# One part of the modulation at a time: 4 KB rows of w_ada, all of layer 2's parts on TensorE, and the ends of the gather pipeline re-cut

## The chip, the cores and the metric

The kernel runs on one core of one Trainium2 chip. The metric is the device time of that core in microseconds (us). MB is 10^6 bytes and KB in the profile is 1024 bytes.

## What is computed

Two layers of a post-norm decoder trunk, for 256 positions of width 1024, in float32. The vector `c` gives, through `w_ada` (1024 x 6144 for each layer), six modulation parts of 1024 values for each layer:

```
cs = silu(c)
for l in range(2):
    mod = cs @ w_ada[l] + b_ada[l]
    sh1, sc1, gt1, sh2, sc2, gt2 = split(mod, 6)
    h = x * (1 + sc1) + sh1
    proj = h @ w_in[l]                    # 1024 x 1440
    mix = concat(o_mla, o_conv, o_swa) @ w_o[l]
    x = layer_norm(ALPHA * x + (1 + gt1) * mix, g_ln1[l], b_ln1[l])
    h = x * (1 + sc2) + sh2
    q = h @ w_pq[l]                       # 8 heads, two halves of 128
    # 16 best of 128 x 128 experts per head and position, from sub_keys[l]
    y = sum over picks of gate * gelu(h . u_tab[e]) * v_tab[e]
    x = layer_norm(ALPHA * x + (1 + gt2) * y, g_ln2[l], b_ln2[l])
```

The last step reads one row of 4 KB from `u_tab` and one from `v_tab` for each of 256 positions, 8 heads and 16 picks in both layers.

## The kernel before, in words

The work after the start-up is a pipeline over 32 turns (`TURNS`): 4 blocks of 128 positions (two layers, two blocks each) by 8 heads. In turn g the 16 picks of one head are handled, and with pick number n = 16 g + k go two gathers of 128 rows of 4 KB each (0.524 MB): `gather_u` (line 697) and `gather_v` (line 709), both issued by GpSimd as indirect DMAs, u ahead of v by 20. U rows lie in the first six places of `ring` (`UR = 6`), v rows in the other eight (`VR = 8`). VectorE multiplies a u row by the block's h and sums it (`product`, line 1305); ScalarE takes the gelu; VectorE makes the coefficients and, after TensorE has turned them (`turn_coef`, line 1748), the matrices `place`; TensorE weighs the v rows in pairs into the banks Y (`weigh`, line 1765). VectorE also picks the experts of a turn in eight parts (`picks`, lines 1243 to 1288), each part behind a product of the turn before. TensorE makes the queries of two heads in one round (`query_products`, line 1705, 512 columns), and the scores of one head (lines 1719 and 1729).

All other work is put between these by slots. A slot is one pick; each job is a generator that yields the slot at which its next step is due, and on each engine, SyncE's DMA queue included, `in_slot_order` sorts the steps by slot, equal slots in the order of the jobs. Each engine works its steps in that order, so one that waits holds up all behind it. `BASE[0] = -140` is where the mixing of the first block begins.

The start-up is the modulation and the mixing (attention, convolution, projections; TensorE, ScalarE and VectorE) of the first block. `w_ada` is taken in chunks of 512 columns, 12 for each layer. A chunk is loaded in two halves of 1 MiB (`ada_load`, line 529), with rows of 2 KB, into places that later hold gathered rows (ring), output weights (wo) or input weights (win). For layer 1 TensorE multiplies a chunk with the vector c in 8 matmuls, which are 16 instructions of 128 x 512, four column groups of the array at a time (`products_of`, line 1400); ScalarE copies the bank out (line 755), and 4 matmuls by a column of ones turn it into columns (line 1415). VectorE adds the bias. For layer 2 the first seven chunks (`ADDED = 7`) are multiplied and summed by VectorE instead, 8 operations each (`summed`, lines 510 and 515), and TensorE only turns the sums (line 1434); chunks 7 to 11 are multiplied by TensorE (line 1400 into bank y, copied by line 765). GpSimd starts the gathers once the ring's places are read, and starts those of v once all 12 chunks are turned (`mod_sums`).

The mixing of a block: inputs turned (line 1457), modulated (793), 1024 x 1440 projection (1469), heads and convolution side by side (1515 to 1592, taps 1643 with diagonals made by ScalarE, 940), exponentials of the scores (880), gate spread out (1380), output projection (1611), norm, turned again (1389), modulated (915). Then the queries.

```
    for c in range(ADA_CHUNKS):               # products, bank copied, turned, kept
        made, copied, turned, kept = ada_slot(c)
            def query_weights():              # SyncE
                        yield TOPK * (last - 3) + 9
                        sp.wait_ge(s["q_half"], last // 2 + 1)
```

## Time and profile before

| what | value |
|---|---|
| median of 3 runs | 1688.05 us (1687.5 to 1688.39) |
| profiled execution, its own time | 1690.93 us |
| its span | 1689.1 us |
| DMA | 662.89 MB, 392 GB/s over the span |
| busy share: TensorE, VectorE, GpSimd, ScalarE | 72%, 63%, 58%, 24% |
| packets of GpSimd's queue (q0) | 148240, 538.63 MB, 80.7% of 16 engines |
| packets of SyncE's queue (q1) | 53378, 123.27 MB, 19.5% |
| chain that ended last | DMA 45%, PE 20%, DVE 17%, POOL 8% |

PE is TensorE, DVE VectorE, ACT ScalarE, POOL GpSimd, SP SyncE. PEclk is the share of TensorE's full clock that was granted (1.00 is 2.4 GHz, 0.50 is 1.2 GHz). A packet carries one row of a transfer. A DMA share a little over 1 in a window means that all 16 engines had packets under way at all times. A timeline's row may merge several instructions; what stands in brackets at its end is the idle time of the engine before it and what ended that.

### The profile page before, as it was taken

How to read it: one execution, taken by the hardware profiler on the slowest of the kernel's cores; microseconds unless marked ns; L12 is line 12 of the kernel's file. 1: busy time of each engine (PE TensorE's matmuls, PEld its weight loads, DVE VectorE, ACT ScalarE, POOL GpSimd, SP SyncE). 2: the span in 40 equal slices, each digit the busy share in tenths (PEclk: the TensorE clock that was granted, in tenths of full speed). 3: DMA queues.
4: the chain of work that ended last, by engine and by line, in shares of the span. 5: the costliest groups of instructions: out<-in, count | busy, mean ns of one | idle time of the engine just before them, and what ended most of it. 6: DMA issues, size and time to landing. Idle time of an engine off the chain costs nothing.

```text
span 1689.1 us, 15654 instructions
## 1 busy us (share of the span) xinstructions
PE 1217.8 (72%) x4762; PEld 495.6 (29%) x4762; DVE 1062.1 (63%) x3052; ACT 411.2 (24%) x984; POOL 980.7 (58%) x1044
## 2 busy tenths in 40 slices
PE   6988847889665768788775668889765657576555
PEld 2475412354221223354221223355211211121111
DVE  0155676587656676576566676676756686677752
ACT  1463210562210021462130112453120021010000
POOL 2000365576656656566566757666766667677763
PEclk8987959999786879999887879999978887787788
DMA  9999999999999999999999999999999999999995
GB/s 364 352 351 345 370 408 408 406 409 388 402 405 409 408 400 403 407 409 397 408 407 410 407 382 392 406 394 339 410 406 409 406 410 406 409 409 409 409 405 222
DMA packets 201700, 662.89 MB, mean 392 GB/s; under 512 B 21458, under 2 KB 21811, under 8 KB 201618
## 3 DMA queue, kind: packets, MB, share of 16 engines
q0 software_dynamic: 148240, 538.63, 80.7%
q1 hardware_dynamic: 53378, 123.27, 19.5%
q8 instruction: 39, 0.64, 0.2%
q14 instruction: 43, 0.35, 0.1%
HBM read 660.78 MB, written 1.05 MB: 392 GB/s over the span
## 4 chain that ended last, share of the span: by engine, by line
DMA 45%; PE 20%; DVE 17%; POOL 8%; issue 6%; ACT 3%; SPq 1%; POOLq 0%; DVEq 0%; ACTq 0%
DMA ring<-in_u_tab,uidx 26%; DMA ring<-in_v_tab,vidx 17%; DVE ring L1305 7%; PE y L1765 6%; POOL ring L697 4%; POOL ring L709 4%; PE qb L1705 3%; PE m L1469 3%; PE m L1643 1%; PE m L1611 1%; DVE junk L1281 1%; DVE eidf L1283 1%; DMA wo<-in_w_ada 1%; DVE junk L1279 1%; PE m L1528 1%
## 5 line engine op out<-in xcount | busy, mean ns | idle before, releaser
L1765 PE MATMUL y<-ring,place 128*32 128x512 f32 x2048 | 627.9, 743 | 386.9 <-DMA ring<-in_v_tab,vidx 347.2
L1305 DVE SCALAR_TENSOR_TENSOR ring<-ring,hp 128x1024 f32<-128x1024 f32 x512 | 619.9, 1216 | 405.0 <-DMA ring<-in_u_tab,uidx 392.2
L697 POOL DMA_INDIRECT ring<-in_u_tab,uidx x512 | 487.4, 952 | 480.9 <-DVE ring L1305 256.9
L709 POOL DMA_INDIRECT ring<-in_v_tab,vidx x512 | 483.4, 944 | 180.1 <-issue 143.2
L1765 PEld LDWEIGHTS y<-ring,place 128*32 128x32 f32 x2048 | 126.7, 123 | 723.3 <-issue 720.4
L1705 PE MATMUL qb<-wpq,hT 128*128 128x512 f32 x256 | 125.9, 634 | 2.5 <-DVE vidx L1326 2.5
L940 ACT ACTIVATE cdiag<-cst,wdT 128x128 f32<-128x128 f32 x248 | 79.2, 391 | 58.9 <-PE m L1643 58.8
L1469 PE MATMUL m<-win,hT 128*128 128x480 f32 x186 | 85.4, 603 | 2.4 <-ACT hT L793 2.4
L1705 PEld LDWEIGHTS qb<-wpq,hT 128*128 128x128 f32 x256 | 48.6, 202 | 80.4 <-issue 80.4
L1643 PE MATMUL m<-cdiag,hc 128*128 128x128 f32 x496 | 70.6, 285 | 0.0
L1643 PEld LDWEIGHTS m<-cdiag,hc 128*128 128x128 f32 x496 | 61.9, 194 | 28.3 <-issue 24.6
L995 ACT ACTIVATE gexp<-best,nbest 128x16 f32<-128x16 f32 x32 | 9.9, 308 | 242.2 <-DVE nbest L1272 242.1
L1611 PE MATMUL m<-wo,hT 128*128 128x512 f32 x112 | 55.5, 622 | 0.0
L982 ACT COPY qT<-qb 128x256 f32<-128x256 f32 x32 | 12.1, 377 | 160.9 <-PE qb L1719 160.9
L1001 ACT ACTIVATE gel<-dots 128x16 f32<-128x16 f32 x32 | 6.9, 216 | 176.5 <-DVE ring L1305 176.4
L1469 PEld LDWEIGHTS m<-win,hT 128*128 128x128 f32 x186 | 36.0, 203 | 46.8 <-issue 46.8
L977 ACT COPY qrow<-qb 128x512 f32<-128x512 f32 x16 | 9.4, 586 | 138.1 <-PE qb L1705 138.1
L1305 DVE DVE_READ_ACCUMULATOR ring<-ring,hp 128x1 f32 x512 | 42.4, 83 | 0.0
L1281 DVE TENSOR_TENSOR junk<-junk,cide 128x432 f32<-128x432 f32 x64 | 39.7, 620 | 2.2
L1283 DVE TENSOR_REDUCE eidf<-junk 128x8 f32<-128x432 f32 x64 | 38.6, 603 | 2.2
L1001 ACT ACT_TABLE_LOAD x31 | 39.8, 1283 | 0.5
L1279 DVE TENSOR_TENSOR junk<-posf,cst 128x432 f32<-128x432 f32 x64 | 38.7, 605 | 0.7
(246 smaller groups left out, 1224.0 us busy)
## 6 DMA issues: line engine op xcount, KB each, us to landing
ring<-in_w_ada SPq DMA_DIRECT2D x34, 1024.0 KB, 12.3
wpq<-in_w_pq SPq DMA_DIRECT2D x28, 1024.0 KB, 13.0
win<-in_w_in SPq DMA_DIRECT2D x31, 720.0 KB, 14.1
wo<-in_w_o SPq DMA_DIRECT2D x20, 512.0 KB, 7.5
win<-in_w_ada SPq DMA_DIRECT2D x8, 1024.0 KB, 13.7
ring<-in_u_tab,uidx POOLq DMA_INDIRECT x512, 13.7
ring<-in_v_tab,vidx POOLq DMA_INDIRECT x512, 13.8
wo<-in_w_ada SPq DMA_DIRECT2D x6, 1024.0 KB, 14.4
```

The lines of the kernel that those rows point to most:

```text
L697: nc.gpsimd.indirect_dma_start(out=ring[:, n % UR, :], out_offset=None, in_=u_flat, in_offset=bass.IndirectOffsetOnAxis(ap=uidx[:, g % 2, ...
L709: nc.gpsimd.indirect_dma_start(out=ring[:, UR + n % VR, :], out_offset=None, in_=v_flat, in_offset=bass.IndirectOffsetOnAxis(ap=vidx[:, g ...
L940: f(cdiag[:, q % DIAGS, :], ident, ACT.Copy, scale=wdT[:, n, 1 + k:2 + k]).then_inc(s["diag_ready"], 1)
L1279: chain(v.tensor_tensor(eq, each(posf[:, cut], NCAND), over(iota_row, TOPK // 2), ALU.is_equal))
L1281: chain(v.tensor_tensor(eq, eq, over(cide[:, :], TOPK // 2), ALU.mult))
L1283: chain(v.tensor_reduce(eidf[:, cut], eq, AX.X, ALU.add))
L1305: v.scalar_tensor_tensor(ring[:, n % UR, :], ring[:, n % UR, :], 1.0, HP[:, :], ALU.mult, ALU.mult, accum_out=dots[:, g % 2, k:k + 1]).the ...
L1469: e = mm(banks[n][:, 0:PROJ_N], hT[:, k, cut], win_w[slot][:, n * PROJ_N:(n + 1) * PROJ_N], start=k == 0, stop=k == KC - 1)
L1611: e = mm(banks[n][:, :], hT[:, k, cut], wo_w[slot][:, n * 512:(n + 1) * 512], start=j == 0, stop=j == KC - 1)
L1643: mm(conv[:, n * P:(n + 1) * P], hc[:, n, k:k + P], cdiag[:, q % DIAGS, :], start=False, stop=False).then_inc(s["diag_used"], 1)
L1705: e = mm(Q_BANK[:, :], hT[:, k, t * P:(t + 1) * P], wpq_w[k // 4][:, k % 4, :], start=k == 0, stop=k == KC - 1)
L1765: e = mm(Y[n][lo:lo + QUAD, :], place[:, g % 2, run_of(k), :], ring[:, UR + (g * TOPK + k) % VR, n * 512:(n + 1) * 512], start=g % PH == 0 ...
```

## The change

Of `w_ada` a whole part of 1024 columns is taken at a time. It is loaded in four quarters of 1 MiB (two blocks of 128 rows each), so a row in memory is 4 KB, and TensorE multiplies a part in 16 matmuls (32 instructions of 128 x 512), both halves of the columns side by side; four matmuls by two columns turn it. VectorE's sums for layer 2 are gone: all six parts are multiplied by TensorE, at the slots of the new `SECOND_SLOT`, and copied by ScalarE into the matrices' room. The order of all loads follows (`ADA_ORDER`), the last part of layer 1 among them. The queries of turns 0 and 1 are made in rounds of their own, 256 columns wide; the second pair's query weights wait for turn 1's round. At the end of the pipeline the last 20 gathers of v take the places of u rows as well (`V_PLACES`). Operations for the convolutions are as before.

```diff
 LAST_SLOT = TURNS * TOPK
-SUMS = 6
-ADDED = 7
-SUM_START = ((34, 0.7), (45.1, 0.18), (46.6, 0.18), (48.1, 0.55), (54.95, 0.4), (58.5, 1.0), (76, 0.1))
-SUM_USED = ((36.9, 39.2), (46.2, 47.05), (47.3, 48.2), (50.5, 52.5), (57.2, 60.5))
-COLUMN_SLOT = (53.36, 53.37, 57.6, 80, 80.1, 80.2, 100.9)
-SECOND_SLOT = {7: -34.5, 8: -33.5, 9: -29, 10: -21, 11: -12}
+SECOND_SLOT = (BASE[0] + 41.5, BASE[0] + 56.9, BASE[0] + 77.5, -35.5, -24, -12)
...
+def query_round(g):
+
+    return g + 1 if g < 2 else g // 2 + 2
+
+
+def in_round(g):
+
+    return g < 2 or g % 2 == 0
+
+
+def round_width(g):
+
+    return 2 * PK if g < 2 else 4 * PK
+
...
+def v_places():
+
+    first = TURNS * TOPK - TOPK - LAG
+    users = {u: [("u_used", n) for n in range(u, TURNS * TOPK, UR)] for u in range(UR)}
+    users.update({UR + v: [] for v in range(VR)})
+    rows_of_u = [(TURNS * TOPK + i) % UR for i in range(UR)]
+    rows_of_v = [UR + (first + i) % VR for i in range(VR)]
+    order = [(rows_of_v if i // 2 % 2 else rows_of_u)[i // 4 * 2 + i % 2] for i in range(2 * UR)] + rows_of_v[UR:]
+    places = []
+    for n in range(TURNS * TOPK):
+        slot = UR + n % VR if n < first else order[(n - first) % len(order)]
+        places.append((slot, users[slot][-1] if users[slot] else None, len(users[slot]) + 1))
+        users[slot].append(("v_used", n))
+    return places
+
+
...
+def ada_slot(part):
+
+    if part == PARTS - 1:
+        return LATE_SLOT[0], LATE_SLOT[1] + 0.7, LATE_SLOT[1] + 1.2, LATE_SLOT[1] + 1.7
+    return tuple(BASE[0] + at for at in ((1, 1.75, 2.25, 3), (3, 3.75, 4.25, 5), (23.2, 23.9, 24.4, 24.9),
+                                         (35.4, 35.8, 38.2, 38.7), (46.5, 47.2, 47.6, 47.95))[part])
 
 
 SK_SLOT = {0: 75, 2: 79}
...
+        ADA_ORDER = (((0, 0), (0, 1, 2, 3)), ((0, 1), (4, 5, 6, 7)), ((0, 2), (0, 1, 2, 3)), ((0, 3), (4, 5, 6, 7)),
+                     ((1, 0), (0, 1, 2, 3)), ((0, 4), (4, 5, 6, 7)), ((1, 1), (0, 1, 2, 3)), ((1, 2), (0, 1, 2, 3)),
+                     ((1, 3), (0, 1, 2, 3)), ((1, 4), (4, 5, 8, 9)), ((1, 5), (10, 3, 4, 5)), ((0, 5), (8, 9, 10, 8)))
...
-                for k in range(4):
-                    ada_load(0, k)
+                for part in range(2):
+                    ada_load(0, part)
                 sp.dma_start(xs[:, :, :], x[0].rearrange("(t p) d -> p t d", p=P)).then_inc(s["x_in"], 16)
                 for k in range(WIN_SLOTS + 1):
                     win_load(0, k)
                 full(sp, ("ad", 0))
-                ada_load(0, 4)
+                ada_load(0, 2, 0, 1)
                 for k in range(WIN_SLOTS + 1, KC):
                     sp.wait_ge(s["win_used"], k - WIN_SLOTS)
                     win_load(0, k)
-                for k in range(5, 8):
-                    full(sp, ("ad", k - 4))
-                    ada_load(0, k)
-                for k in range(2):
-                    yield ada_slot(k + 4)[0] + 0.5
-                    full(sp, ("ad", k + 4))
-                    ada_load(1, k)
-                for k in range(8, 10):
-                    yield ada_slot(k - 2)[0] + 0.5
-                    full(sp, ("ad", k - 2))
-                    ada_load(0, k)
-                yield BASE[0] + 56.5
+                ada_load(0, 2, 2, 3)
+                full(sp, ("ad", 1))
+                ada_load(0, 3)
+                yield ada_slot(2)[0] + 0.5
+                full(sp, ("ad", 2))
+                ada_load(1, 0)
+                yield ada_slot(3)[0] + 0.5
+                full(sp, ("ad", 3))
+                ada_load(0, 4)
+                yield BASE[0] + 47.2
                 for half in range(2):
                     wpq_load(0, 0, half)
             def chunks_in_win():
                 yield -62
                 full(sp, ("sk3", 0))
-                ada_load(1, 8)
-                ada_load(1, 11, 0)
-                yield SECOND_SLOT[8] + 0.1
-                sp.wait_ge(s["mod_full"], 8 - ADDED + 1)
-                ada_load(1, 11, 1)
-                ada_load(0, 10, 0)
-                yield SECOND_SLOT[11] + 0.1
-                sp.wait_ge(s["mod_full"], 11 - ADDED + 1)
-                ada_load(0, 10, 1)
-                ada_load(0, 11, 0)
-                yield ada_slot(10)[0] + 0.1
-                full(sp, ("ad", 10))
-                ada_load(0, 11, 1)
+                ada_load(1, 4, 2, 3)
+                ada_load(1, 5, 0)
+                yield SECOND_SLOT[3] + 0.1
+                sp.wait_ge(s["mod_full"], 4)
+                ada_load(1, 5, 1)
+                yield SECOND_SLOT[4] + 0.1
+                sp.wait_ge(s["mod_full"], 5)
+                ada_load(1, 5, 2, 3)
+                ada_load(0, 5, 0, 1)
+                yield SECOND_SLOT[5] + 0.1
+                sp.wait_ge(s["mod_full"], 6)
+                ada_load(0, 5, 2)
+                yield LATE_SLOT[0] + 0.1
+                sp.wait_ge(s["late_used"], 1)
+                ada_load(0, 5, 3)
 
             def second_modulation():
-                for c in range(2, ADDED):
-                    for half in range(2):
-                        yield BASE[0] + SUM_USED[c - 2][half]
-                        added(sp, c - 2, half)
-                        ada_load(1, c, half)
+                for part in range(1, 4):
+                    yield SECOND_SLOT[part - 1] + 0.1
+                    sp.wait_ge(s["mod_full"], part)
+                    ada_load(1, part)
+
+            def fifth_part():
                 yield BASE[0] + 74.5
                 full(sp, ("w1", 0))
-                ada_load(1, 7)
-                yield BASE[0] + 76.9
-                added(sp, 5, 1)
-                ada_load(1, 9)
-                yield SECOND_SLOT[7] + 0.1
-                sp.wait_ge(s["mod_full"], 1)
-                ada_load(1, 10)
+                ada_load(1, 4, 0, 1)
...
             def query_weights():
                 for g, l, pair, last in wpq_loads():
                     if last is not None:
-                        yield TOPK * (last - 3) + 9
-                        sp.wait_ge(s["q_half"], last // 2 + 1)
+                        at = TOPK * ((last or 1) - 3)
+                        yield at + 9
+                        sp.wait_ge(s["q_half"], query_round(last or 1) - 1)
                         wpq_load(l, pair, 0)
-                        yield TOPK * (last - 3) + (25 if last else 13)
-                        sp.wait_ge(s["q_made"], last // 2 + 1)
+                        yield at + (25 if last else 13)
+                        sp.wait_ge(s["q_made"], query_round(last or 1))
                         wpq_load(l, pair, 1)
...
-                if n >= VR:
-                    pool.wait_ge(s["v_used"], n - VR + 1)
+                slot, before, _ = V_PLACES[n]
+                if before:
+                    pool.wait_ge(s[before[0]], before[1] + 1)
                 nc.gpsimd.indirect_dma_start(
-                    out=ring[:, UR + n % VR, :], out_offset=None, in_=v_flat,
+                    out=ring[:, slot, :], out_offset=None, in_=v_flat,
...
-            added(pool, ADDED - 1, 1)
+            pool.wait_ge(s["mod_full"], 4)
             for n in range(-TOPK, TURNS * TOPK + LAG):
-                if n + TOPK == 4:
-                    pool.wait_ge(s["mod_full"], 3)
                 if n + TOPK < TURNS * TOPK:
                     gather_u(*divmod(n + TOPK, TOPK))
                 if n == LAG:
-                    pool.wait_ge(s["mod_sums"], ADA_CHUNKS)
+                    pool.wait_ge(s["mod_sums"], PARTS)
                 if n >= LAG:
...
             def second_rows():
-                for c in range(ADDED, ADA_CHUNKS):
+                for c in range(PARTS):
                     yield SECOND_SLOT[c] + 0.2
-                    act.wait_ge(s["mod_full"], c - ADDED + 1)
-                    if c == ADDED:
-                        full(act, ("as", 9))
-                    else:
+                    act.wait_ge(s["mod_full"], c + 1)
+                    if c:
                         act.wait_ge(s["mod_sums"], c)
-                    copy(rowbuf[:, :], Y[0][:, :]).then_inc(s["mod_rows"], 1)
+                    copy(second_row, Y[0][:, :]).then_inc(s["mod_rows"], 1)
...
-            def products_of(l, c, bank):
-
-                for k in range(KC):
-                    if k % 4 == 0:
-                        place_, held = ada_place(l, c, k // 4)
+            def products_of(l, part, bank, ks=range(KC)):
+
+                for k in ks:
+                    if k % 2 == 0:
+                        place_, held = ada_place(l, part, k // 2)
                         pe.wait_ge(s[f"ada_in{place_}"], 16 * held)
-                    w = ada_places[place_][:, k % 4, :]
-                    q = k % 4 * QUAD
-                    e = mm(bank[q:q + QUAD, :], ccol[:, k:k + 1].to_broadcast([P, QUAD]), w,
-                           start=k < P // QUAD, stop=k >= KC - P // QUAD, tile_position=(0, q))
+                    for side in range(2):
+                        q = (2 * side + k % 2) * QUAD
+                        e = mm(bank[q:q + QUAD, :], ccol[:, k:k + 1].to_broadcast([P, QUAD]),
+                               ada_places[place_][:, k % 2, side * ADA_N:(side + 1) * ADA_N],
+                               start=k < 2, stop=k >= KC - 2, tile_position=(0, q))
                 return e
+            def row_columns(to, row):
+
+                for q in range(KC // 2):
+                    e = mm(to[:, q:KC:KC // 2], row[:, q * P:(q + 1) * P], pick_rows, start=True, stop=True)
+                return e
...
             def second_columns():
-                for c in range(ADA_CHUNKS):
-                    if c < ADDED:
-                        yield BASE[0] + COLUMN_SLOT[c]
-                        added(pe, c, 1)
-                    else:
-                        yield SECOND_SLOT[c]
-                        if c > ADDED:
-                            pe.wait_ge(s["mod_rows"], c - ADDED)
-                        products_of(1, c, Y[0]).then_inc(s["mod_full"], 1)
-                        yield SECOND_SLOT[c] + 0.3
-                        pe.wait_ge(s["mod_rows"], c - ADDED + 1)
+                for c in range(PARTS):
+                    yield SECOND_SLOT[c]
                     if c == 0:
                         pe.wait_ge(s["cols_out"], 1)
-                    src, by = (sums_of(c), ones[:, 0:1]) if c < ADDED else (rowbuf, pick_rows)
-                    for q in range(ADA_C):
-                        e = mm(MOD_SUMS[:, c * ADA_C + q:c * ADA_C + q + 1], src[:, q * P:(q + 1) * P], by,
-                               start=True, stop=True)
-                    e.then_inc(s["mod_sums"], 1)
+                    else:
+                        pe.wait_ge(s["mod_rows"], c)
+                    products_of(1, c, Y[0]).then_inc(s["mod_full"], 1)
+                    yield SECOND_SLOT[c] + 0.3
+                    pe.wait_ge(s["mod_rows"], c + 1)
+                    row_columns(MOD_SUMS[:, c * KC:(c + 1) * KC], second_row).then_inc(s["mod_sums"], 1)
...
+                n, lo = round_width(g), 2 * PK if g == 1 else 0
                 for k in ks:
-                    e = mm(Q_BANK[:, :], hT[:, k, t * P:(t + 1) * P], wpq_w[k // 4][:, k % 4, :],
+                    e = mm(Q_BANK[:, 0:n], hT[:, k, t * P:(t + 1) * P], wpq_w[k // 4][:, k % 4, lo:lo + n],
                            start=k == 0, stop=k == KC - 1)
-                if ks[-1] == 3:
+                if ks[-1] == 3 and g:
                     e.then_inc(s["q_half"], 1)
...
-                        if 5 <= k < 9 and (i + 3) % 2 == 0:
+                        if 5 <= k < 9 and in_round(i + 3):
                             query_products(i + 3, range(2 * k - 10, 2 * k - 8))
```

## Rows read from the trace of the kernel before

**Rows 1.** The page: what the 16 DMA engines moved, span in 40 slices.

```profile
GB/s 364 352 351 345 370 408 408 406 409 388 402 405 409 408 400 403 407 409 397 408 407 410 407 382 392 406 394 339 410 406 409 406 410 406 409 409 409 409 405 222
```

**Rows 2.** Stages by window: busy us (x instructions) per engine, PEclk, DMA share, GB/s.

```profile
6.00:28.00 22.00, 16.06 (x78) 4.73 (x82) 0.33 (x2) 2.11 (x5) 0.00 (x0) 0.98 1.05 389
...
28.00:42.00 14.00, 10.83 (x37) 6.90 (x30) 0.60 (x4) 3.50 (x9) 7.04 (x11) 0.50 1.02 410
...
84.00:86.00 2.00, 1.48 (x14) 1.29 (x13) 0.00 (x0) 2.00 (x7) 0.00 (x0) 1.00 0.83 242
...
150.00:168.00 18.00, 14.21 (x46) 10.02 (x47) 7.44 (x14) 9.67 (x22) 0.00 (x0) 0.62 1.05 390
...
0.00:184.43 184.43, 153.91 (x768) 94.55 (x768) 65.42 (x161) 70.52 (x189) 9.91 (x21) 0.85 0.97 350
...
217.00:1000.00 783.00, 565.48 (x2159) 225.32 (x2160) 519.42 (x1548) 197.66 (x479) 498.32 (x528) 0.85 1.03 405
```

**Rows 3.** Timeline of TensorE, start-up: start us, us, engine, line, operation, count, idle before.

```profile
27.59 1.94 PE L1400 MATMUL m<-wo,ccol 128*32 128x512 f32 x8 [1.55 <-DMA wo<-in_w_ada]
...
29.45 1.87 PE L1415 MATMUL m<-cst,rowbuf 128*128 128x1 f32 x8
...
62.52 3.64 PE L1400 MATMUL m<-ring,ccol 128*32 128x512 f32 x32 [1.89 <-ACT vs L812]
...
80.97 1.92 PE L1400 MATMUL m<-ring,ccol 128*32 128x512 f32 x16
...
92.95 2.94 PE L1643 MATMUL m<-cdiag,hc 128*128 128x128 f32 x24
...
106.08 1.84 PE L1415 MATMUL m<-cst,rowbuf 128*128 128x1 f32 x8 [2.96 <-ACT rowbuf L755]
...
133.83 7.11 PE L1611 MATMUL m<-ring,hT 128*128 128x512 f32 x16
...
154.37 1.97 PE L1389 MATMUL m<-cst,xs 128*128 128x128 f32 x8 [3.79 <-ACT xs L745]
...
161.11 10.00 PE L1705 MATMUL qb<-wpq,hT 128*128 128x512 f32 x16
...
198.69 5.40 PE L1705 MATMUL qb<-wpq,hT 128*128 128x512 f32 x12
```

**Rows 4.** Timeline of ScalarE, start-up.

```profile
98.47 1.28 ACT L878 ACT_TABLE_LOAD   x1
...
156.46 2.91 ACT L915 ACTIVATE hT<-m,modc 128x128 f32<-128x128 f32 x8 [2.14 <-PE m L1389]
```

**Rows 5.** Timeline of VectorE, start-up and the first gathers.

```profile
117.69 3.11 DVE L515 SCALAR_TENSOR_TENSOR ring<-ring,ccol 128x512 f32<-128x512 f32 x4 [5.78 <-DMA ring<-in_w_ada]
...
183.38 0.17 DVE L1285 CAST uidx<-eidf 128x16 uint32<-128x16 f32 x1
...
223.01 0.48 DVE L1243 MAX8 top<-sc 128x8 f32<-128x128 f32 x2
```

**Rows 6.** Timeline of SyncE's DMA queue: the second pair's query weights.

```profile
167.71 3.80 SPq L540 DMA_DIRECT2D wpq<-in_w_pq  x2
```

**Rows 7.** DMA queues from 200 to 210 us: packets, MB, share of 16 engines.

```profile
q0 software_dynamic: 647, 2.32, 59.2%
...
q1 hardware_dynamic: 849, 1.68, 44.4%
```

**Rows 8.** Timeline of GpSimd, the last gathers.

```profile
1641.92 0.93 POOL L709 DMA_INDIRECT ring<-in_v_tab,vidx  x1 [4.17 <-PE y L1765]
...
1668.26 0.94 POOL L709 DMA_INDIRECT ring<-in_v_tab,vidx  x1 [0.30 <-issue]
```

**Rows 9.** Timeline of TensorE, the last group.

```profile
1655.82 1.91 PE L1765 MATMUL y<-ring,place 128*32 128x512 f32 x8 [0.50 <-issue]
...
1675.01 1.91 PE L1765 MATMUL y<-ring,place 128*32 128x512 f32 x8 [0.60 <-DMA ring<-in_v_tab,vidx]
```

**Rows 10.** The end by window, columns as in rows 2.

```profile
1645.00:1676.00 31.00, 21.89 (x92) 5.54 (x90) 3.33 (x11) 1.50 (x2) 14.99 (x16) 0.94 0.83 307
```

More of the change, by code:

```diff
@@ L77 @@
 ADA_N = 512
-ADA_CHUNKS = 6 * D // ADA_N
-ADA_C = ADA_N // P
+PARTS = 6
+QUARTERS = 4
 COLS_B = 6 * KC
@@ L363, in build, with ada_place @@
         ring_all = ring[:, :, :].rearrange("p s n -> p (s n)")
[L364 to L386 removed]
+        quarter_n = KC // QUARTERS * D
+        win_w = [view(win, j * D_IN, D_IN) for j in range(WIN_SLOTS)] + [view(ring_all, 6 * quarter_n, D_IN)]
+        ada_places = [view(ring_all, b * quarter_n, KC // QUARTERS, D) for b in range(6)] + \
+            [view(wo, b * quarter_n, KC // QUARTERS, D) for b in range(2)] + \
+            [view(win, b * quarter_n, KC // QUARTERS, D) for b in range(3)]
+        ADA_ORDER = (((0, 0), (0, 1, 2, 3)), ((0, 1), (4, 5, 6, 7)), ((0, 2), (0, 1, 2, 3)), ((0, 3), (4, 5, 6, 7)),
+                     ((1, 0), (0, 1, 2, 3)), ((0, 4), (4, 5, 6, 7)), ((1, 1), (0, 1, 2, 3)), ((1, 2), (0, 1, 2, 3)),
+                     ((1, 3), (0, 1, 2, 3)), ((1, 4), (4, 5, 8, 9)), ((1, 5), (10, 3, 4, 5)), ((0, 5), (8, 9, 10, 8)))
+        def ada_place(l, part, j):
+            held = {}
+            for what, places in ADA_ORDER:
+                for n, place_ in enumerate(places):
+                    held[place_] = held.get(place_, 0) + 1
+                    if (what, n) == ((l, part), j):
+                        return place_, held[place_]
         def wo_slot(m, j):
@@ L458, in build @@
         s = {n: ctx.enter_context(nc.semaphore(n)) for n in names}
-        u_in = [ctx.enter_context(nc.semaphore(f"u_in{i}")) for i in range(UR)]
-        v_in = [ctx.enter_context(nc.semaphore(f"v_in{i}")) for i in range(VR)]
+        row_in = [ctx.enter_context(nc.semaphore(f"row_in{i}")) for i in range(UR + VR)]
         def full(eng, name):
@@ L549, in first_output_weights @@
                 yield BASE[0] + 47
-                full(sp, ("ad", 8))
-                for j in range(WO_SLOTS):
-                    wo_load(0, j)
-                yield BASE[0] + 53.5
-                full(sp, ("ad", 9))
-                for j in range(WO_SLOTS, KC):
+                full(sp, ("ad", 4))
+                for j in range(KC):
                     wo_load(0, j)
@@ L747, in modulation @@
             def modulation():
-                for k in range(ADA_CHUNKS):
+                for k in range(PARTS):
                     yield ada_slot(k)[1]
-                    if k == 10:
-                        act.wait_ge(s["mod_sums"], ADA_CHUNKS)
-                    elif k:
+                    if k:
                         full(act, ("as", k - 1))
@@ L1068, in first_modulation @@
             def first_modulation():
-                for k in range(ADA_CHUNKS):
+                for k in range(PARTS):
                     yield ada_slot(k)[3]
@@ L1826, in shape_constants @@
         k[:, C_COLUMN + q * QUAD:C_COLUMN + (q + 1) * QUAD] = TOKS * q + i // TOPK == m
-    k[:, C_PICKROW:C_PICKROW + 1] = i % QUAD == 0
+    for side in range(2):
+        k[:, C_PICKROW + side:C_PICKROW + side + 1] = (i % QUAD == 0) & (i // (P // 2) == side)
     return k
```

138 lines of the change are left out of this document (43 added, 95 removed).

## The prediction

> **What bounds the kernel now.** I read the page first: but for the start-up and the last slice the DMA engines move 400 to 410 GB/s, with three short dips [rows 1]. From 217 to 1000 us they have packets under way all the time, at 405 GB/s [rows 2]. So the middle is bound by the bytes, which the change leaves alone. What it can move is the DMA engines' idle time at the two ends, and the rate at which w_ada goes. I therefore keep a ledger: how many MB have gone when the gathers start, and after that every missing MB costs 1/0.405 = 2.47 us.
>
> The windows give the ledger before: by 184.43 us, the first gather's issue, 350 GB/s x 184.43 = 64.5 MB [rows 2]. While 2 KB rows stream the share is over 1 and the rate 389; with x, w_in and the small weights it is 410 [rows 2]. At 387 to 389, 64.5 MB take 166 to 167 us, so about 17 us were idle. At the end 31 us run at 307 GB/s, a share of 0.83 [rows 10].
>
> **The part that is sure: 4 KB rows.** No 4 KB w_ada load is in the trace. The nearest rows are 410 (mixed rows of 4 and 5.8 KB) and 405 (gathered 4 KB rows); 389 is the bound if nothing changes [rows 2]. I take 408. For 64.5 MB that would save 64.5 x (1/0.387 - 1/0.408) = 8.6 us of transfer. It is worth that only where loads are always waiting.
>
> **The start-up with the new order.** Times are starts or ends in the changed kernel.
> - To the projection: 8.4 MB are still needed first. They land about 1.1 us sooner. The second last chunk's turning, 1.87 us, goes [rows 3]. I take 3.0 us sooner, part 1's own turning staying (two columns for one; the trace has only one-column ones, 1.84 to 1.87 us for 8 instructions at 1.2 GHz, and I price them alike).
> - Part 2: two copies and two turnings become one, but the copy now waits for all 32 instructions (3.64 us [rows 3]). The gain of some 1 us is partly lost: with the 3.0 before, the work behind it is 2.5 us sooner in all.
> - The loads SyncE can issue up to part 3 of layer 1: constants 0.53, four parts 16.78, x 1.05, w_in 5.90, small 1.63: 25.9 MB, of which 0.94 in the first 6 us. They end at 6 + 24.95/0.408 = 67.2. Layer 2's part 0 (4.19 MB, 10.3 us) follows at once, to 77.5. The next load needs part 3 read: 80.97 - 2.5 + 3.8 (a chunk of 16 instructions takes 1.92, a part two of them [rows 3]) = 82.3, and data flow 1.5 us after a release (the chunk at 80.97 ends at 82.9; the window 84 to 86 is 0.83 full [rows 2, 3]). **Idle 6.3 us.**
> - Part 4 of layer 1: 83.8 to 94.1. Then part 1 of layer 2, which needs part 0 multiplied at slot 41.5, behind the scores (their end at 92.95 was 10.1 us behind the chunk's [rows 3], so about 92.4), a step of taps and 3.84 us: 97.1. Data at 98.6. **Idle 4.5 us.** These products hold ScalarE's diagonals, hence the exponentials queued behind them: their table load, at 98.47 before [rows 4], comes at about 101.5, and the turning at 106.08 [rows 3] at about 109. The 2.96 us gap ahead of it shrinks, so the clock may hold: I keep half, and the convolution ends 2 us later.
> - Behind the convolution the chunk (1.92), its turning and the turnings of sums are gone, and so are VectorE's 3.11 us of sums after a 5.78 us wait for data, in front of the convolution's statistics [rows 5]. This gives 3.5 to 5 us back. Part 1 of layer 2 at slot 56.9 takes 3.84 us at 2.4 GHz or 7.7 at 1.2; I take 6, as this stretch begins cold, and 1 for turning. It ends at 131.1. Meanwhile part 1, w_o, w_pq and the keys (11.5 MB, with 2 KB and 0.5 KB rows among them) run to 128.2. **Idle 4.4 us** to 132.6.
> - Part 2 of layer 2 runs to 142.9. The output projection, from 133.83 before [rows 3], comes 1 to 2 us sooner and releases 2.1 MB with data from 147.8 to 153.0. **Idle 4.9 us.**
> - Slot 77.5: part 2 is multiplied right behind the transposes of the norm, and ScalarE's copy of it stands ahead of h (2.91 us [rows 4]). Before, 4.8 us of turnings stood between the transposes and the queries (156.34 to 161.11 [rows 3]); now 6.3 + 0.9 + 2.9. SyncE's wait for these products also holds the three loads for win, whose places are free once the keys are turned. The products end near 161.1, data flow at 162.6. **Idle 9.6 us.** Then 7.34 MB to 180.6 and 1.05 to 183.2, part 3 being multiplied (about 175) well before.
> - Turn 0's queries: 16 instructions of 256 columns are not in the trace. Half of 5.40/12 us each is 3.6 us, half of what 1.2 GHz gives is 7; the ones of 512 took 10.0 [rows 3]. I take 5. Scores, picks and the index follow as before, and the first gather, behind an index at 183.38 before [rows 5], goes at 182 to 183.
>
> Sum: 60.5 MB by 183.2, so 61.0 by 184.43 against 64.5. The 3.5 MB are **8.6 us later**, though the gathers start 2 us sooner. Less 0.5 us for the 4 MB of w_ada that ran behind that point at 2 KB. VectorE's saved sums themselves are worth nothing further: they stood beside loads.
>
> **The tail.** Gathers 494 to 511 of v wait for eight places: GpSimd idles 4.17 us at 1641.92 and the last issue is at 1668.26 [rows 8]. With 14 places nothing waits long; issues at 1.25 us end near 1661. The 9.5 MB that remain at 1645 (307 x 31 us [rows 10]) take 23.3 us at 408, to 1668.3. TensorE's eight pairs start at 1655.82, when the last coefficients are there, which stays, and take 1.91 us each, so they end near 1671 instead of 1676.9 [rows 9]. **5.8 us sooner**; bounds 4 and 6.5, by a wait for u rows 506 and 507 in front, and by the data alone.
>
> **Sum.** +8.6 - 0.5 - 5.8 = +2.3 us. The profiled execution took 1690.93 (span 1689.1), 2.9 over the median, so it would be 1693.2; against the median 1688.05, 1690.3. About 0.2% (3.4 us) is what a measurement can tell, so this is "no change", on the slow side.
>
> **Rivals.**
> - *The clock holds* (0.20). In start-up the granted clock was 0.50 from 28 to 42 and 0.62 on average from 150 to 168, behind waits and single-column turnings [rows 2]. If the products keep TensorE at 2.4 GHz, parts 1 and 2 of layer 2 take 3.84 us each, the projection comes 5 us sooner, the loads at 162.6 come at 156.7, and by 184.43 there are 63.4 MB: 2.8 us for 8.6. Sum -3.5: 1684.6. Against it: both products follow waits for other engines. The Trainium skill (TensorE: Matmul & The Clock Gate, "What's actually happening") says that the throttled state is the default and activity releases it; by that rule this rival gains, and the rows agree that the clock is at half behind quiet stretches.
> - *The clock stays low* (0.10). Both products at 7.7 us and no shift: loads at about 170, 58 MB by 184.43, 16 us late: 1697.8.
> - *Late query weights* (0.18). The second pair's w_pq was issued at 167.71 [rows 6]. Now it stands on SyncE behind the wait for part 4 and behind 4.2 MB, from about 187 on, beside the gathers. At 1.68 MB in 10 us [rows 7] these 6.3 MB end at 224, the scores of turn 2 follow 6 us later. VectorE wants them about 2 us before its 223.01 [rows 5], and with it stuck u gathers stop after 23. From 183 the engines have 21 MB, enough until 235. The mechanism decides once the weights land after 229; at a third of the rate instead (233) the engines idle to about 243, +8 us: 1698.3. The Trainium skill (DMA: Bandwidth & Descriptors, "Queues, rings and completion order") says that an engine takes turns between queues packet by packet; by that rule 2 KB rows against 4 KB rows get a third of the bytes, and this rival would be the forecast. Rows 7 agree only in part: 42% of the bytes went to them, the gathers not always waiting.
> - *The rows do nothing* (0.05), or *the tail gives nothing* (0.05): 389 stays, or the pairs wait as before; 1696 to 1697.
>
> **How the numbers follow.** The forecast has 0.42: 1686 to 1694 is its own range. Faster by over 0.2% holds most of the first rival, 0.18. Slower takes the three slow cases, 0.38, less their mild ends, plus the upper end of the forecast's own: 0.40. Same is 0.42. The range reaches from just under the first rival to the late weights.
>
> **What would show it.** Right: windows of w_ada at 405 or more; DMA gaps before 84, 98, 132, 147 and 162; about 61 MB at 184.43; first u gather at 182 to 183; no rate below 380 from 190 to 250; v issues without a 4 us gap and the last pair ending 12 us before the span's end. Wrong: over 63 MB at 184.43, or a PEclk of 1.00 through 120 to 165 (first rival); VectorE waiting for turn 2's scores with DMA idle near 240 (third); a gap of 4 us still in the last v gathers.

## The result and the profile after

| | before | after |
|---|---|---|
| median of 5 runs | 1688.05 us | 1695.70 us (1694.75 to 1698.25) |
| ratio, 95% interval | | 1.0044 [1.0033, 1.0055] |
| profiled execution, its span | 1690.93, 1689.1 us | 1695.12, 1693.3 us |

The change costs about 7.5 us, clear of noise. It was forecast at +2.3, "no change", with 0.40 on slower. The result lies outside the 1686 to 1694 that the forecast gave as its own range, and inside the stated range only because that reaches up to the late query weights (1698.3).

Page of the changed kernel, GB/s in 40 slices, against [rows 1]:

```profile
GB/s 375 362 350 269 371 409 408 406 409 393 405 402 410 408 408 408 406 409 397 408 399 410 408 401 393 406 378 330 410 407 409 406 408 407 409 409 409 409 410 228
```

Its windows, against [rows 2, 10]; the three of 5 us are stretches of the start-up in which the queue was dry for some or all of the time ("dry": no transfer was waiting for the DMA engines):

```profile
6.00:28.00 22.00, 13.75 (x74) 2.95 (x74) 0.17 (x1) 0.94 (x3) 0.00 (x0) 0.86 1.02 405
28.00:42.00 14.00, 10.29 (x37) 5.27 (x30) 0.45 (x3) 3.49 (x9) 7.04 (x11) 0.73 1.02 410
...
140.00:145.00 5.00, 4.29 (x21) 2.35 (x19) 3.40 (x5) 1.75 (x4) 0.00 (x0) 1.00 0.33 86
150.00:155.00 5.00, 4.71 (x35) 1.23 (x34) 0.00 (x0) 0.21 (x1) 0.00 (x0) 0.84 0.00 0
175.00:180.00 5.00, 4.29 (x37) 1.26 (x36) 4.69 (x15) 1.26 (x4) 0.00 (x0) 1.00 0.47 189
...
150.00:168.00 18.00, 14.61 (x89) 7.86 (x92) 0.00 (x0) 6.94 (x19) 0.00 (x0) 0.86 0.69 260
0.00:184.43 184.43, 147.64 (x835) 83.70 (x835) 25.15 (x100) 71.62 (x193) 12.84 (x23) 0.91 0.88 337
0.00:280.00 280.00, 204.06 (x1023) 105.42 (x1023) 83.42 (x273) 82.75 (x216) 60.94 (x74) 0.85 0.93 361
217.00:1000.00 783.00, 572.27 (x2185) 225.66 (x2185) 517.27 (x1531) 199.11 (x481) 494.59 (x526) 0.86 1.03 406
1645.00:1676.00 31.00, 24.14 (x104) 7.06 (x100) 6.10 (x15) 2.67 (x4) 16.75 (x18) 0.92 0.93 372
```

The wide rows do what was forecast: 405 GB/s from 6 to 28 us for 389. But slice 4 of the page fell from 345 to 269 GB/s, and by 184.43 us there are 337 x 0.18443 = 62.15 MB instead of 64.5. The middle is as before.

TensorE's timeline, changed kernel, against [rows 3]:

```profile
57.88 3.64 PE L1370 MATMUL m<-ring,ccol 128*32 128x512 f32 x32
...
91.18 3.64 PE L1370 MATMUL y<-ring,ccol 128*32 128x512 f32 x32
...
107.31 1.84 PE L1378 MATMUL m<-cst,rowbuf 128*128 128x2 f32 x8 [2.84 <-ACT rowbuf L732]
...
121.86 3.64 PE L1370 MATMUL y<-ring,ccol 128*32 128x512 f32 x32
...
128.13 7.11 PE L1584 MATMUL m<-ring,hT 128*128 128x512 f32 x16
...
148.66 1.97 PE L1359 MATMUL m<-cst,xs 128*128 128x128 f32 x8 [3.79 <-ACT xs L724]
150.56 4.14 PE L1370 MATMUL y<-ring,ccol 128*32 128x512 f32 x32
...
158.23 5.41 PE L1679 MATMUL qb<-wpq,hT 128*128 128x256 f32 x16 [1.75 <-ACT hT L890]
...
165.65 3.64 PE L1370 MATMUL y<-ring,ccol 128*32 128x512 f32 x32
...
207.00 3.75 PE L1679 MATMUL qb<-wpq,hT 128*128 128x512 f32 x4 [16.20 <-DMA wpq<-in_w_pq]
```

TensorE is ahead of before at every station up to the first queries (output projection 128.13 for 133.83, queries 158.23 for 161.11), and part 2 of layer 2 at 150.56 stands behind 3.79 us of idle time and in front of the queries. Meanwhile nothing is transferred. SyncE's queue shows why: its next loads, four for ring at 154.78 and the three for win behind them, are issued when those products are done (154.70).

```profile
157.12 2.06 SPq L517 DMA_DIRECT2D win<-in_w_ada  x3
169.35 10.60 SPq L517 DMA_DIRECT2D ring<-in_w_ada  x3
...
181.30 2.71 SPq L528 DMA_DIRECT2D wpq<-in_w_pq  x2
```

The last line, against [rows 6]: the second pair's query weights go at 181.30 instead of 167.71. The start of the first gather (GpSimd) and of the last, against [rows 8]:

```profile
180.82 1.02 POOL L677 DMA_INDIRECT ring<-in_u_tab,uidx  x1 [144.03 <-DVE uidx L1255]
...
1666.31 0.94 POOL L690 DMA_INDIRECT ring<-in_v_tab,vidx  x1 [0.30 <-issue]
```

The gathers start 3.6 us sooner than before, yet the 33rd product (turn 2) starts at 281.39 for 275.73, 5.7 us later, and the last one at 1652.39 for 1646.91, 5.5 later. So the whole loss is there by 280 us; from the last product to the span's end it is 40.9 us for 42.2: the tail gave 1.3.

**One ledger for all runs.** Up to 280 us before had 369 x 0.28 = 103.3 MB, the changed kernel 361 x 0.28 = 101.1. Each missing MB costs 1/0.405 = 2.47 us: 5.4, less 1.3 of the tail, gives 4.1; the spans differ by 4.2. (The profiled execution of before was 2.9 over its median, that of after 0.6 under; hence 4.2 here and 7.5 in the ratio.) The runs below are read by this ledger. It is bookkeeping: from the 33rd product to the last, all 14 executions profiled here took 1369.2 to 1372.6 us, so what is late at 280 us is late at the end. It tells where time is lost; why, only the experiments tell.

### The profile page after: what moved, and what is told of

Read it like the earlier page. It is cut to its first block, busy times and chain, and to the rows that moved or that the text cites. A ratio compares the mean times of both kernels' runs of the same rounds, so it can differ in the third digit from the quotient of the medians.

```text
span 1693.3 us, 15621 instructions
## 1 busy us (share of the span) xinstructions
PE 1214.1 (72%) x4794; PEld 481.0 (28%) x4794; DVE 1022.1 (60%) x2990; ACT 408.1 (24%) x980; POOL 977.8 (58%) x1044
## 4 chain that ended last, share of the span: by engine, by line
DMA 49%; PE 21%; DVE 13%; POOL 7%; issue 5%; ACT 4%; SPq 0%; POOLq 0%; DVEq 0%; ACTq 0%
DMA ring<-in_u_tab,uidx 24%; DMA ring<-in_v_tab,vidx 21%; PE y L1739 7%; DVE ring L1275 6%; POOL ring L677 4%; PE qb L1679 4%; POOL ring L690 3%; PE m L1616 2%; DMA wpq<-in_w_pq 2%; DMA wo<-in_w_ada 1%; ACT rows L855 1%; PE m L1442 1%; PE m L1584 1%; PE y L1370 1%; DVE junk L1251 1%
## 5 line engine op out<-in xcount | busy, mean ns | idle before, releaser
L1679 PE MATMUL qb<-wpq,hT 128*128 128x512 f32 (+1 forms) x272 | 127.5, 613 | 18.0 <-DMA wpq<-in_w_pq 16.2
L1679 PEld LDWEIGHTS qb<-wpq,hT 128*128 128x128 f32 x272 | 52.4, 204 | 93.4 <-issue 90.4
L953 ACT COPY qrow<-qb 128x512 f32<-128x512 f32 (+1 forms) x17 | 9.5, 561 | 146.7 <-PE qb L1679 146.7
L1275 DVE DVE_READ_ACCUMULATOR ring<-ring,hp 128x1 f32 x512 | 42.2, 82 | 0.0
## 6 DMA issues: line engine op xcount, KB each, us to landing
win<-in_w_ada SPq DMA_DIRECT2D x7, 1024.0 KB, 16.2
```

The lines of the kernel that those rows point to most:

```text
L1275: v.scalar_tensor_tensor(ring[:, n % UR, :], ring[:, n % UR, :], 1.0, HP[:, :], ALU.mult, ALU.mult, accum_out=dots[:, g % 2, k:k + 1]).the ...
L1679: e = mm(Q_BANK[:, 0:n], hT[:, k, t * P:(t + 1) * P], wpq_w[k // 4][:, k % 4, lo:lo + n], start=k == 0, stop=k == KC - 1)
```

## The experiments

Experiments 1, 4, 5 and 6 ran on one chip, 2, 3, 7 and 8 on a second, 9 to 11 on a third, 12 on a fourth, each with runs of the kernel before; what is given is the ratio to those, and differences between experiments are differences of ratios times 1688 us. "Changed" is the kernel after. All but the second are built from it. One piece of the change was not undone alone: that TensorE and not VectorE sums layer 2's first parts.

**1. Tail back.** `slot = UR + n % VR` for every n.

> The changed kernel with the v rows' places as before the change (V_PLACES always gives UR + n % VR); all else of the change stays. My prediction's step (the engines' mean idle time in the last 31 us is time lost): 5.8 us longer than the changed kernel, 1701.5, with a 4 us gap in the last v gathers. Rival, from the changed kernel's trace: there the last eight pairs of v rows land 2.56 us apart, a full row per 1.28 us, though the 16 engines' mean share falls to 0.04 to 0.07 in the last 4 us. So one engine is behind the other 15 by some 4 us, its packets alone pace the rows, and the stall that the change removed was time in which that engine caught up. Then only the stall's excess over this lag was to be had: 1 to 1.5 us, 1697.0, and the last v row lands 6 to 7 us after its issue instead of 12.8. Undecided between them at 1698 to 1700.

Measured 1.0054 [1.0041, 1.0068], 1.7 us over the changed kernel; the intervals overlap. In the profiled executions the last product to the last v row's landing takes 27.7 us, 26.7 in the changed kernel. GpSimd's stall returned (3.97 us at 1648.38), and the last v row lands 6.5 us after its issue for 12.8, as the rival said. The ratios alone do not tell the gain from nothing, but they exclude 5.8 us. The traces are sharper: from the last product to the span's end it is 42.2 and 41.9 us in the two executions with the old places (before, tail back) and 40.9 to 41.0 in all twelve with the new ones. Removing the stall is worth 1.0 to 1.3 us.

**2. Tail alone, on the kernel before.** `V_PLACES`, and one semaphore per place for rows of both kinds.

> The kernel before the change with the new places of the last 20 v rows alone. My prediction priced this at 5.8 us: 1682. By the theory of the lagging engine (one engine 4.3 us behind the other 15 in the rows before the end, against a stall of 4.2 us in which it caught up) it gives 1 us, within 0.5 to 2: 1687, and the lag in the last row is back at 4 us instead of 0.2.

0.9994 [0.9985, 1.0003]: 1 us, not told from nothing by itself, and 5.8 (0.9966) lies outside. The last issue is 9 us sooner than in [rows 8], the last pair 2.8 us, of which 1.5 were already there at the last product (1645.37 for 1646.91):

```profile
1659.28 0.94 POOL L728 DMA_INDIRECT ring<-in_v_tab,vidx  x1 [0.30 <-PE y L1784]
```

```profile
1672.22 1.91 PE L1784 MATMUL y<-ring,place 128*32 128x512 f32 x8 [0.61 <-DMA ring<-in_v_tab,vidx]
```

Why, the landing records show. A gather is done when all 16 engines have reported. For four of the last 22 rows, the times (us) of the first, the 15th and the 16th report:

```
before        1639.8 1642.6 1646.9   1651.4 1652.9 1655.7   1665.1 1665.8 1666.0   1674.0 1674.7 1674.9
before, tail  1638.8 1641.4 1645.4   1647.8 1650.4 1654.3   1656.7 1659.3 1663.3   1665.7 1668.9 1672.1
changed       1645.2 1648.2 1652.4   1654.1 1657.1 1661.3   1663.1 1666.1 1670.3   1672.0 1675.0 1679.1
tail back     1646.8 1648.8 1653.6   1657.7 1659.2 1662.4   1671.1 1672.2 1672.3   1680.3 1681.1 1681.2
```

Where the gathers do not pause before the end, the last engine reports 3.2 to 4.8 us behind the 15th. Where GpSimd stalls for v places (first and last line) this lag falls to 0.2: the one late engine catches up while the others are idle. The mean share of 0.83 in [rows 10] was 15 engines running out, not time lost. In the changed kernel the idle time only moved behind the 15 engines' end; the windows there:

```profile
1669.00:1670.00 1.00, 0.88 (x5) 0.34 (x7) 0.00 (x0) 0.00 (x0) 0.00 (x0) 1.00 1.02 406
1672.00:1673.00 1.00, 1.00 (x8) 0.28 (x4) 0.00 (x0) 0.00 (x0) 0.00 (x0) 1.00 0.71 287
...
1675.00:1679.00 4.00, 3.01 (x14) 0.60 (x10) 0.00 (x0) 0.00 (x0) 0.00 (x0) 1.00 0.06 24
```

A share of 0.06 is one engine of 16, and TensorE's pairs wait for it, 2.56 us apart as in mid-stream:

```profile
1671.68 1.91 PE L1739 MATMUL y<-ring,place 128*32 128x512 f32 x8 [0.65 <-DMA ring<-in_v_tab,vidx]
...
1679.24 1.91 PE L1739 MATMUL y<-ring,place 128*32 128x512 f32 x8 [0.61 <-DMA ring<-in_v_tab,vidx]
```

The Trainium skill (DMA: Bandwidth & Descriptors, "Latency and other measured facts") says that DMA engines 7 and 15 are usually slower than the others in traces, and its best guess at the cause holds only for transfers that GpSimd issues. The trace agrees that an engine is behind, though in these rows it is one, by 3.2 to 4.8 us; which one the records do not say.

**3. Narrow rows.** Each quarter as two transfers of 512 columns (2 KB rows), on two counts of the semaphore.

> The changed kernel with every quarter of w_ada loaded as two transfers of 512 columns, so with rows of 2 KB as before the change; all the rest is the change's. If wide rows are worth what the rate says (389 for 408 GB/s on the 50.3 MB of w_ada, where the queue does not run dry): 4 to 6 us longer, 1700.5, and the 6 to 28 us window at 389 GB/s. Rival: the start-up of the changed kernel hangs on releases and TensorE, so slower rows only fill its idle time: 0 to 2 us longer, 1696.5.

1.0060 [1.0046, 1.0073], 2.7 us over the changed kernel and between the two expectations; the intervals overlap, so it is anything from 0 to 5 us or so. From 6 to 28 us it ran at 385 GB/s for 405, by 184.43 us 329 for 337, 1.5 MB less or 3.6 us. Its profiled execution was 7.6 us over its own median, so nothing later is read from it, and these numbers are one execution's too. The best estimate for the wide rows is 3 us, less than the 8.6 us of transfer in the prediction; that the rest falls into dry stretches is argued, not shown.

**4. Scores first.** ScalarE's copy of turn 0's scores waited behind that of part 3 (made 165.7, copied 169.84):

```profile
169.35 0.59 ACT L740 COPY place<-y 128x512 f32<-128x512 f32 x1 [4.40 <-PE y L1370]
169.84 0.38 ACT L965 COPY sc<-qb 128x256 f32<-128x256 f32 x1
```

```diff
-                    yield SECOND_SLOT[c] + 0.2
+                    yield SECOND_SLOT[c] + (0.6 if c == 3 else 0.2)
```

> The changed kernel, with ScalarE's copy of layer 2's part 3 put behind the copy of turn 0's scores, which waited for it (scores made at 165.7 us, copied at 169.84). Theory A (the copy holds up the picks, hence the first gather, in a stretch where the DMA queues are dry, 175 to 181 us): the scores are copied at 166, the first gather goes 3.7 to 4.1 us sooner, at about 177, the rate in 175 to 180 rises from 189 GB/s to over 350, and the time is 3 to 4 us shorter: 1692. Theory B (the start of the gathers is not what the end hangs on, since u gathers stop after six rows until VectorE multiplies): products start sooner too but v gathers wait for the modulation as before; 0 to 1 us: 1695.

1.0039 [1.0025, 1.0052]. The first gather goes at 177.68, 3.1 us sooner, but 360 x 0.28 = 100.8 MB by 280 us is no more than the 101.1 of the changed kernel, and the time is the same within noise. An early gather only fetches early what is fetched anyway, while SyncE's loads still wait: theory B.

**5. Loads for win early.** `yield -62` becomes `yield -62.45` in `chunks_in_win`.

> The changed kernel, with the three loads into win's places queued ahead of SyncE's wait for layer 2's part 2 (slot -62.45 for -62). The queue was dry from 150 to 155 us while these 3.1 MB waited behind that wait with their places free. My prediction's ledger by the idle time of that stretch alone: 5 to 7 us shorter, 1689. Rival: the loads that follow hang on other releases, so the gap moves: the queue runs dry at 168 instead of 176, until part 3 is multiplied and the first gather goes at 181; the bytes at 184.4 us stay at 62 MB and the time within 1 us of 1695.7.

1.0049 [1.0035, 1.0063], no gain. The three loads go at 144.29 instead of 157.12, and the gap moved as the rival said (170 to 175 us ran at 411 GB/s in the changed kernel):

```profile
150.00:155.00 5.00, 5.00 (x33) 1.10 (x32) 0.00 (x0) 0.00 (x0) 0.00 (x0) 0.68 1.03 411
...
170.00:175.00 5.00, 3.82 (x29) 2.81 (x30) 2.29 (x14) 2.14 (x3) 0.00 (x0) 1.00 0.44 133
175.00:180.00 5.00, 5.00 (x37) 2.83 (x39) 4.72 (x29) 0.40 (x2) 0.00 (x0) 1.00 0.19 77
```

**6. Both, and part 4 at slot -30.**

> The changed kernel with three moves of order: the win loads early, the scores' copy first, and layer 2's part 4 multiplied at slot -30 instead of -24, ahead of turn 1's queries, so that the rest of w_ada is released while the queue would be dry. If the time is set by the bytes that have gone when the gathers start: the gaps at 150 to 155 and at 175 to 180 are filled, 3.5 to 5 MB more are gone by 184.4 us than the 62.15 of the changed kernel, and the time is 6 to 9 us shorter, 1687 to 1690, no slower than the kernel before. If the loads' place in SyncE's order made no difference: as the run with the scores first, 1692.

1.0032 [1.0022, 1.0042], 2 us less of the 6 to 9 expected; part 4 was multiplied at 175.38, as in the changed kernel (175.36), since part 3 (waiting for data until 170.35) stood in front. Moving loads and copies alone does little; the next experiment moves a release by TensorE.

**7. Part 2 in the gap.** TensorE multiplies part 2 in its 3.79 us wait for the norm, ScalarE copies it behind the norm.

```diff
-SECOND_SLOT = (BASE[0] + 41.5, BASE[0] + 56.9, BASE[0] + 77.5, -35.5, -24, -12)
+SECOND_SLOT = (BASE[0] + 41.5, BASE[0] + 56.9, BASE[0] + 76.5, -35.5, -24, -12)
...
-                    yield SECOND_SLOT[c] + 0.2
+                    yield SECOND_SLOT[c] + (0.2, 0.2, 0.4, 0.2, 0.2, 0.2)[c]
...
-                    yield SECOND_SLOT[c] + 0.3
+                    yield SECOND_SLOT[c] + (1.1 if c == 2 else 0.3)
```

> The changed kernel with layer 2's part 2 multiplied at slot 76.5 instead of 77.5: TensorE does it in the 3.8 us in which it waits for the norm (145.5 to 149 us) and not behind the transposes, and ScalarE copies it behind the norm. Its places are released at 149.3 instead of 154.7 and h, the queries and the scores come 4 to 5 us sooner. If the order in that place is the main loss: the gap at 150 to 155 us goes, 2 MB more are gone by 184.4 us, time 4 to 6 us shorter, 1690.5. If, as the run with the win loads early showed, what is loaded sooner only leaves the queue dry later, until parts 3 and 4 are multiplied: 1 to 2 us shorter, 1694.

1.0009 [1.0000, 1.0018]: 5.9 us less, the 4 to 6 of the first expectation. This one product, moved with its copy and its turning, gives back most of the loss:

```profile
141.86 3.64 PE L1370 MATMUL y<-ring,ccol 128*32 128x512 f32 x32
145.72 1.09 PE L1359 MATMUL m<-cst,xs 128*128 128x128 f32 x8 [0.22 <-ACT xs L724]
```

```profile
147.72 2.29 SPq L517 DMA_DIRECT2D win<-in_w_ada  x3
162.11 10.60 SPq L517 DMA_DIRECT2D ring<-in_w_ada  x3
```

```profile
150.00:165.00 15.00, 13.37 (x72) 8.70 (x73) 1.81 (x11) 5.51 (x13) 0.00 (x0) 0.81 1.02 410
```

The loads and the release by part 3 come 9 and 7 us sooner, and 372 x 0.28 = 104.2 MB are gone by 280 us. (That execution was 2.5 us under its own median, and from 75 to 90 us, before the move acts, it ran at 351 GB/s for 301; the 5.9 us are from the ratios.)

**8. The same with the scores first.**

> The same, with the copy of turn 0's scores ahead of the copy of part 3 as well. If both act on one chain (release of part 3's places, its products, the first gather): 5 to 8 us shorter than the changed kernel, 1688 to 1690.5, first gather at 172. If only the bytes up to about 280 us count, and these are held by the releases of parts 4 and 5: as the run before, 1694, with products starting at 178 and the same product 32 at 281.

1.0005 [0.9995, 1.0016]: not to be told from 7, as in 4, though the first gather went at 171.90, as expected.

**9. Part 4 at slot -30 as well.**

> The changed kernel with part 2 in TensorE's idle time before the norm, the scores' copy first, and part 4 multiplied at slot -30, ahead of turn 1's queries. The queue was still dry for 5 us from 168 to 174 us with part 2 moved, until part 4's products, which stood behind 3.6 us of queries. If releases bound the start-up, this closes 3 us of that: 1.5 to 3 us less than the run with two moves (1.0005 of before), so 0.999 of before, faster than the kernel before by 1 to 2 us. If its loads come late enough that the products wait for data anyway: the same as that run.

0.9991 [0.9982, 1.0000]; by 280 us 374 x 0.28 = 104.7 MB. SyncE's wait for part 4's products ends at 170.81 instead of 175.15 in experiment 8, where part 2 was multiplied at the same time (144.37 and 144.47). A weak gain, 2.4 us on experiment 8 and 1.5 on the kernel before, in the direction expected; the intervals of 8 and 9 still overlap.

**10. Part 0 at slot 39.5 too.**

> The same, and layer 2's part 0 multiplied at slot 39.5 instead of 41.5, in the middle of the first block's scores: its places are released some 3 us sooner, which shortens the dry stretch from 90 to 96 us. If every dry microsecond of the queue counts: 2 to 3 us less than the kernel without this move. If the scores and exponentials behind it bound the convolution's end and so every later release: 0 to 3 us more.

0.9991 [0.9982, 1.0000], no difference: from 90 to 105 us the rate rose from 291 to 351 GB/s, from 120 to 135 it fell from 373 to 302. The gap moved.

**11. One round of queries,** on the changed kernel: `query_round`, `in_round` and `round_width` as before the change.

> The changed kernel with the queries of turns 0 and 1 in one round of 512 columns, as before the change, and the second pair's query weights freed by it. Part 3 of layer 2 and the scores then stand behind 7.3 to 10 us of queries instead of 3.7 to 5.4. My prediction: the small round saves about 5 us up to the first gather. If that counts like the order of part 2: 2 to 4 us longer than the changed kernel, 1698.5. If only the releases count and the weights of turn 2's queries (waited for 16 us in the changed kernel, until 207) do too: 0 to 2 us longer or even shorter, 1695.7, with that wait gone.

1.0016 [1.0007, 1.0025]: 4.7 us shorter, past both expectations in size, though the queries took 7.13 us for 5.41 and the first gather went at 184.51. The round frees the second pair's weights while the queue is dry:

```profile
163.71 0.37 SPq L528 DMA_DIRECT2D wpq<-in_w_pq  x1
...
173.45 0.47 SPq L528 DMA_DIRECT2D wpq<-in_w_pq  x1
```

```profile
175.00:184.43 9.43, 7.32 (x59) 4.05 (x57) 8.32 (x41) 2.52 (x7) 0.00 (x0) 0.87 1.04 397
```

In the changed kernel that stretch ran at 253 GB/s. The wait for turn 2's weights, 16.2 us until 207.00, is gone as well: these queries start at 197.59. The run undoes both at once, the width of the round and the late weights; that the weights and not the width give the gain is read from the rates.

**12. Experiment 9 with one round of queries.**

> The kernel with part 2, the scores' copy and part 4 moved (0.9991 of before), and with one round of 512 columns for the queries of turns 0 and 1. In the changed kernel that round was worth 4 to 5 us, since it frees 2.1 MB of query weights for a dry queue. If that is its whole worth, it has little left to fill here, 1 us or so of the 165 to 175 us stretch (358 GB/s), against 3.6 us more of queries: 0.9985 to 0.9995 of before, no difference from the kernel without it. If queries of one round are better in themselves: 2 us or more shorter, 0.998.

0.9970 [0.9959, 0.9981], median 1682.62 against 1687.92: 5 us faster than the kernel before. One round gives 3.5 us here (0.0021), where I had expected one at most. From 165 us on the queue is not dry:

```profile
165.00:175.00 10.00, 8.36 (x74) 4.65 (x66) 6.97 (x33) 3.48 (x7) 1.63 (x2) 1.00 1.02 373
175.00:184.43 9.43, 7.38 (x38) 2.38 (x38) 2.25 (x8) 1.10 (x3) 5.04 (x6) 0.64 1.02 410
0.00:184.43 184.43, 151.97 (x853) 80.81 (x853) 27.41 (x108) 71.34 (x192) 16.58 (x27) 0.91 0.95 364
```

364 x 0.18443 = 67.1 MB stand against 62.15 in the changed kernel. How the 3.5 us divide is not settled: from 75 to 90 us, where both kernels have the same order of work, this execution moved 356 GB/s and that of experiment 9 moved 271, so single executions differ by 1.3 MB from chance alone, and only the ratios compare two kernels.

The ledger against all of them (the last column is 1689.1, plus 2.47 us for each MB under 103.3, less 1.3 for the tail where the places are the new ones):

| kernel | ratio | MB by 280 us | span | by the ledger |
|---|---|---|---|---|
| changed | 1.0044 | 101.1 | 1693.3 | 1693.2 |
| tail back | 1.0054 | 100.2 | 1695.5 | 1696.7 |
| tail alone, on before | 0.9994 | 103.9 | 1686.3 | 1686.4 |
| narrow rows | 1.0060 | 96.6 | 1703.3 | 1704.3 |
| scores first | 1.0039 | 100.8 | 1692.5 | 1694.0 |
| win early | 1.0049 | 100.0 | 1695.0 | 1696.0 |
| reordered | 1.0032 | 101.1 | 1692.8 | 1693.2 |
| one round | 1.0016 | 101.9 | 1690.0 | 1691.3 |
| part 2 in the gap | 1.0009 | 104.2 | 1686.3 | 1685.6 |
| and scores first | 1.0005 | 103.0 | 1689.7 | 1688.5 |
| and part 4 | 0.9991 | 104.7 | 1682.5 | 1684.3 |
| and part 0 | 0.9991 | 104.2 | 1685.1 | 1685.6 |
| part 4 and one round | 0.9970 | 106.1 | 1680.0 | 1680.9 |

One unit in the rate's last digit is 0.7 us. All agree within 2 us, though most have an order of work of their own.

## Why the prediction was right and wrong

- **The ledger, and that the bytes gone before the gathers take over decide: right**, in every run. By 184.43 us 61.0 MB were forecast, 62.15 came.
- **The idle times of the queue: four places of five right, the sum by luck.** Added up over windows of 1 us, the queue of the changed kernel was dry for 3.3 us near 80 (forecast 6.3), 3.7 near 94 (4.5), 0.5 near 127 (4.4), 5.8 from 137 to 144 (4.9), 6.9 from 149 to 157 (9.6), and for 2.8 from 177 to 180, where none was forecast: 23 us against 29.7. Products came sooner than forecast, most of the first five stretches were shorter, and the sixth, unforeseen, took part of that back.
- **4 KB rows: right in rate** (405 for a forecast 408). Undone, they cost 2.7 us.
- **To the projection, 3.0 us sooner: right in size** (34.56 for 38.14; in experiment 2, with the start-up of before, it was 36.51, so chance makes up 1 to 2 us of any such pair). The work behind part 2 came 4.3 us sooner, not 2.5.
- **The clock: the first rival's half came true.** PEclk was 1.00 for 0.57 from 120 to 135 us (1.00 in all twelve kernels with the new start-up, 0.61 in experiment 2) and 0.86 for 0.62 from 150 to 168. From 28 to 42 it was 0.73 for 0.50, but that is chance: experiment 2 had 0.71 there and experiment 4 0.53. Part 1 of layer 2 took 3.64 us, not 6, and ended at 125.5, not 131.1; part 2 ended at 154.7, not 161.1; the turning at 107.31 still took 1.84 us, as at 1.2 GHz.
- **But that rival's time, 1684.6, was wrong, as its 63.4 MB were.** Loads at 157 instead of 162.6 only emptied the queue sooner, at 175, where my ledger let all data flow to 183.2. Part 3's release lets out only 1 MB, as the prediction had it, and all else is behind part 4; but for the rival I counted bytes as if data flowed on behind that. Experiment 5 shows it: three loads 13 us earlier, and the same time.
- **Idle 9.6 us at slot 77.5: the right place.** It named SyncE's wait and the queries behind the products; some 6.9 us were dry there, and experiment 7 gives the price, 5.9 us.
- **Turn 0's queries at 5 us: right (5.41), and their sign wrong.** I counted what the small round saves on the way to the gathers and not that 2.1 MB of weights leave the dry stretch. Experiment 11: it costs 4.7 us.
- **Late query weights: half.** This rival is what the upper end of the range was for, and the result lies there without its stall. The wait came (16.20 us, until 207.00, before the 229 from which it decides) and VectorE never stalled for it. Its cost was in the ledger, at the other end.
- **An early first gather is worth little by itself** (experiments 4 and 8), as the prediction's "though the gathers start 2 us sooner" had it.
- **The tail, -5.8: the step that failed.** "The 9.5 MB that remain take 23.3 us at 408" treats 16 engines as one. With the lag of 4.3 us the bytes of the last engine end 4 us later: 1.0 to 1.3 us were left (experiments 1 and 2). With 1.0 the sum is +8.1 - 1.0 = +7.1, against 7.5 measured. The head agrees to a microsecond in the medians; the two profiled executions show only 5.5 of it, so part of that may be chance. The stated range held 1695.7 by luck: it reached so far for the late weights, and what filled it was the 4.8 us that this term was mis-sized.

## What to carry to other kernels

Count bytes up to the point from which the queue is never dry again; an earlier load, a shorter product or an earlier consumer counts only if it raises that number. When places are recycled, look for the product that releases the next load and put it into an idle time of its engine, and let whatever needs no release (here weights that one round frees early) fill the dry stretch. Before pricing a dip in the mean DMA share at the end of a stream, compare the last engine's report with the 15th: a dip no longer than that lag costs almost nothing.

## What the runs showed of the hardware

One of the 16 engines lags and recovers. In the kernel before and the changed one the last report of a gathered row came at most 1.5 and 2.6 us behind the 15th up to 300 us. It fell further behind step by step while the stream did not pause, to 5.4 near 1008 us before and 6.4 near 1012 in the changed kernel, stood at 0.2 and 1.1 near 1181 to 1185 us, behind the page's dip to 339 and 330 GB/s, and at 4.4 and 4.2 again before the end. That it is one and the same engine is an inference. So a long stream without pauses has a hidden tail, here of some 3 to 4 us, that no share or rate shows until it ends.

Loads of `w_ada` that keep all engines busy ran at 389 and 385 GB/s with 2 KB rows (before and experiment 3, 6 to 28 us) and at 405 with 4 KB rows (the changed kernel).
